# One block kernel, the expert stage: first expert result of a token written as a plain row with the residual, second one added, scatters by whole blocks

## Chip, cores and metric

The kernel runs on one core of a Trainium2 chip, in one launch. The time is device microseconds. The three timed runs of the kernel before took 1466.17, 1467.01 and 1469.45 us; the median is 1467.01 us. The profile was taken in another execution of the same program.

## The reference, cut to what matters

A decoder block on 1,024 tokens of 1,024 values, all float32: a gated linear attention branch and a differential attention branch, merged into `x`, and then a mixture of 32 experts of which each token uses two.

```python
x = x + gate1 * (merged @ w_out[l])
h2 = rms_norm(x, norm2_g[l]) * (1.0 + scale2) + shift2
y = hier_moe(h2, ...)          # two experts per token, of one group of eight
x = x + gate2 * y
# in hier_moe, for the rows xi of a block and its expert e:
(jax.nn.silu(xi @ w1[e]) * (xi @ w3[e])) @ w2[e]
yb = (yb * slot_w[:, None]).astype(h.dtype)
out = jnp.zeros((T + 1, D), h.dtype).at[slot_tok].add(yb)[:T]
```

## The kernel before, in words

**Stages.** The first two thirds of the span hold the modulation, projections, both branches and the merge. Then, tile by tile of 128 tokens, the kernel writes `x` after the branches (x1 below) to `out` in HBM, and x1 divided by its root mean square to `xn_rows`, both by SyncE (L550 and L552). VectorE picks two experts for each token and builds slot tables (L2727 to L2785). From about 939 us on, the expert stage runs.

**The expert stage** has 21 blocks of 128 slots (`NB`, L49). Block number n of the order of work holds four groups of 32 slots, each of one expert; `TURN[n]` (L51) is the block's column in the tables. The first three blocks (`NFB`) hold four experts fixed ahead of the routing. Slots that no token fills carry a row number past the last token, and the bounds check of the indirect DMA drops them.

**Work of one block.** GpSimd gathers its 128 rows from `xn_rows` (`gather`, L739, the DMA is L743). TensorE turns them (`rows_in`, L1392), VectorE and ScalarE scale them into `xT` (`rows_read`), TensorE multiplies with w1 and w3 (`up`, L1447; 128 matrix instructions of 32 columns), VectorE forms the product with the gate (`hidden`, L2794), TensorE turns it (`turn_hh`) and multiplies with w2 (`down`, L1483; 64 instructions). VectorE multiplies the result with the token's share and gate2 in one instruction over 1,024 values (`weighted`, L2801), and GpSimd adds it to `out` in HBM with an accumulating indirect DMA (`scatter`, L747, the DMA is L758).

**Order on TensorE** (L1534 to L1542), for each n from 3 on: `turn_hh(n-1)`, `up(n)`, `rows_in(n+1)`, `down(n-1)`. TensorE runs its queue in this order, so a wait in `rows_in` holds everything behind it.

**Order on GpSimd** (L774 to L779), for each n: first `gather(n+4)`, which waits until `rows_in(n+2)` has read the buffer (there are two `xg` buffers), and then `scatter(n)`, which waits for `weighted(n)` and, before each of its DMAs, for the landing of the scatter DMA before it. A token can stand twice in one block under two experts, and an accumulating DMA must not name a row twice. So most blocks are scattered in two pieces, one for each expert (`SEGS`, L78): 35 scatter DMAs for 21 blocks, whose pieces have 128 slots together. The shifted index columns of the second pieces come from `shifted_slots` (L1514, six small matrix instructions) and `segments` (L2787).

**Weights.** SyncE loads 2 MB for each of w1, w3 and w2 of each expert into ten buffers (L585 to L603). A load waits until the last user of its buffer is done.

**End.** The last block is merged by a matrix product (`same_rows`, `merged`) and scattered once.

Of the kernel before, what the change touches and what calls it, by code (L numbers as in the profile page):

```python
# [77 lines left out]
SEGS = []  # L78
for _b in range(NB):
    _q = QUADS[_b]  # L80
    SEGS.append([(0, P)] if max(_q) < len(FIXED) or _b == NB - 1 else
                [(G * _q.index(r), G * (_q.index(r) + _q.count(r))) for r in sorted(set(_q))])
SEG_END = [sum(len(x) for x in SEGS[:b + 1]) for b in range(NB)]
UO = NB % 2
XG_END = [(NB + 1) // 2, NB // 2]
# [14 lines left out]
cact_1 rows_tr mod1_ps mod1_done rope_step rope_arg rope_sin  # L100
# [7 lines left out]
alr_ones glr_mm glr_done gv_moved z_step g_done cum_mm dec_mm eb_done dec_done  # L108
# [6 lines left out]
ew_ld0 ew_ld1 ew_ld2 ew_ld3 ew_ld4 ew_ld5 ew_ld6 ew_ld7 ew_ld8 ew_ld9 tis_ready xg_ld0 xg_ld1 m_tr m_evd m_eva m1_mm m_silu m_hh m2_tr m_hhT m2_mm mg_in mg_mm m_wt m_y sc_done  # L115
ovf_ready
# [3 lines left out]
N_EARLY = 8  # L120
N_SMALL = 21


def build(nc, io, out):

    with ExitStack() as ctx:
# [7 lines left out]
        xh_ld, xg_ld = [s["xh_ld0"], s["xh_ld1"]], [s["xg_ld0"], s["xg_ld1"]]  # L134
# [5 lines left out]
        xn_rows = nc.dram_tensor("xn_rows", [T, D], F32, kind="Internal").ap()  # L140
        wr_rows = nc.dram_tensor("wr_rows", [D, NR], F32, kind="Internal").ap()
# [105 lines left out]
        seg_tok = R2[:, 7952:7952 + 3 * NB].bitcast(I32).rearrange("p (x b) -> p x b", x=3)  # L247
# [95 lines left out]
        same, spare = (R2[:, 2048 + 1024 * UO + P * x:2176 + 1024 * UO + P * x] for x in range(2))  # L343
        doubles, row_f, row_i = R2[:, 7872:7873], R2[:, 7873:7874], R2[:, 7874:7875].bitcast(I32)
        xg = [R2[:, 1024 * i:1024 * (i + 1)] for i in range(2)]
        xT = [R2[:, 2048 + 1024 * i:3072 + 1024 * i].rearrange("p (k t) -> p k t", k=KT) for i in range(2)]
# [28 lines left out]
        def _(sp_):  # L375
# [241 lines left out]
            e.wait_ge(s["sc_done"], 16 * SEG_END[NB - 1])  # L617
# [3 lines left out]
        def _(e):  # L621
# [37 lines left out]
            e.memset(alrT, 1.0).then_inc(s["alr_ones"], 1)  # L659
# [74 lines left out]
            e.memset(R2[:, 0:2048], 0.0).then_inc(s["mask0"], 1)  # L734
# [4 lines left out]
            def gather(n, u):  # L739
                rows_done = NA * P if n == 0 else T  # L740
                if n >= 2:
                    e.wait_ge(s["m_tr"], 2 * n)
                e.indirect_dma_start(xg[u], None, xn_rows[0:rows_done],  # L743
                                     bass.IndirectOffsetOnAxis(tab_tok[:, TURN[n]:TURN[n] + 1], 0),
                                     bounds_check=rows_done - 1, oob_is_err=False).then_inc(xg_ld[u], 16)

            def scatter(n, u):  # L747
                e.wait_ge(s["m_y"], n + 2 if n < NB - 1 else n + 3)
                for i, (p0, p1) in enumerate(SEGS[n]):
                    if SEG_END[n] - len(SEGS[n]) + i > 0:  # L750
                        e.wait_ge(s["sc_done"], 16 * (SEG_END[n] - len(SEGS[n]) + i))
                    v = TURN[n]
                    idx = tab_tok[0:p1, v:v + 1] if p0 == 0 else seg_tok[0:p1 - p0, p0 // G - 1, v:v + 1]
                    rows_out = yb[u][p0:p1, :]
                    if n == NB - 1:
                        e.wait_ge(s["mg_in"], 3)
                        idx, rows_out = row_i, xg[u]
                    e.indirect_dma_start(out, bass.IndirectOffsetOnAxis(idx, 0), rows_out, None,  # L758
                                         compute_op=ALU.add, bounds_check=T - 1, oob_is_err=False).then_inc(s["sc_done"], 16)
# [4 lines left out]
            gather(0, 0)  # L764
# [4 lines left out]
            gather(1, 1)  # L769
            e.wait_ge(s["tab_done"], 3)  # L770
            gather(2, 0)
            e.wait_ge(s["tab_done"], 5)
            gather(3, 1)
            for n in range(NB):  # L774
                if n + 4 < NB:
                    gather(n + 4, n % 2)
                if n == NFB:
                    e.wait_ge(s["tab_done"], 6)
                scatter(n, n % 2)  # L779
            e.wait_ge(s["ovf_ready"], 1)  # L780
            n_ov = e.value_load(ovf[0:1, MAXOV:MAXOV + 1], min_val=0, max_val=MAXOV)  # L781
            with e.If(n_ov > 0):
                with e.Fori(0, n_ov) as j:
# [4 lines left out]
                    e.indirect_dma_start(xg[UO], None, xn_rows,  # L788
                                         bass.IndirectOffsetOnAxis(tig[:, :], 0),
                                         bounds_check=T - 1, oob_is_err=False).then_inc(xg_ld[UO], 16)  # L790
                    wait_apart(e, (s["m_y"], NB + j + 3), (s["sc_done"], 16 * (SEG_END[NB - 1] + j)))
                    e.indirect_dma_start(out, bass.IndirectOffsetOnAxis(tis[:, :], 0), yb[UO], None,
                                         compute_op=ALU.add, bounds_check=T - 1, oob_is_err=False).then_inc(s["sc_done"], 16)
                    wait_apart(e, (s["sc_done"], 16 * (SEG_END[NB - 1] + j + 1)))
# [3 lines left out]
        def _(e):  # L798
# [593 lines left out]
            def rows_in(n, u, k):  # L1392
                e.wait_ge(xg_ld[u], 16 * (k + 1))
# [22 lines left out]
            rows_in(0, 0, 0)  # L1416
# [30 lines left out]
            def up(n, u):  # L1447
# [5 lines left out]
                for w in range(2):  # L1453
                    for k in range(KT):
# [7 lines left out]
                        for j, r in enumerate(q):  # L1462
                            last = mm(bank(2 + w)[G * j:G * (j + 1), :], xT[u][:, k, G * j:G * (j + 1)],
                                      ew_up[BUF[w, r]][:, k, :], k == 0, k == KT - 1)
# [49 lines left out]
            def shifted_slots():  # L1514
                e.wait_ge(s["tab_done"], 5)
                e.wait_ge(s["ovf_ready"], 1)
                for x in range(3):
                    last = mm(bank(5)[0:P - G * (x + 1), 96 + x * NB:96 + (x + 1) * NB], ident[:, G * (x + 1):P], tab_gap[:, 0:NB])
                last.then_inc(s["rt_sums_mm"], 1)

            up(0, 0)
            rank_rows()
            rows_in(1, 1, 0)
            turn_hh(0)
            up(1, 1)
            slot_tables(0)
            rows_in(2, 0, 1)
            turn_hh(1)
            up(2, 0)
            down(0)  # L1530
            rows_in(3, 1, 1)
            down(1)
            shifted_slots()
            for n in range(3, NB):  # L1534
                turn_hh(n - 1)
                up(n, n % 2)
# [3 lines left out]
                if n + 1 < NB:  # L1540
                    rows_in(n + 1, (n + 1) % 2, (n + 1) // 2)
# [8 lines left out]
            with e.If(n_ov > 0):  # L1550
                with e.Fori(0, n_ov) as j:
                    n = NB + j
                    rows_in(n, UO, XG_END[UO] + j)
# [3 lines left out]
                    for w in range(2):  # L1557
                        e.wait_ge(ew_ld[w], 16 * (LOADS[w] + j + 1))
                        for k in range(KT):
                            last = mm(bank(2 + w), xT[UO][:, k, :], ew_up[w][:, k, :], k == 0, k == KT - 1)  # L1560
# [12 lines left out]
        def _(e):  # L1573
# [73 lines left out]
            e.wait_ge(s["rope_arg"], 1)  # L1647
# [25 lines left out]
            e.wait_ge(s["alr_ones"], 1)  # L1673
# [189 lines left out]
            def rows_read_alone():  # L1863
                e.wait_ge(s["m_tr"], 3)
                for k in range(KT):
                    if k == 4:
                        e.wait_ge(s["m_tr"], 4)
                    act(xT[0][:, k, :], bank(k // 4)[:, (k % 4) * P:(k % 4 + 1) * P], ACT.Identity,
# [40 lines left out]
            def rows_read(n, u):  # L1909
                e.wait_ge(s["m_tr"], 2 * n + 4)  # L1910
                for k in range(4):
                    act(xT[u][:, 4 + k, :], bank(1)[:, k * P:(k + 1) * P], ACT.Identity,
# [14 lines left out]
            rows_read(1, 1)  # L1927
            hh_read(0)
            silu(1)
            rows_read(2, 0)  # L1930
            silu(2)
            hh_read(1)
            rows_read(3, 1)
            for n in range(3, NB):
                hh_read(n - 1)
                silu(n)
                if n + 1 < NB:
                    rows_read(n + 1, (n + 1) % 2)
            hh_read(NB - 1)
            e.wait_ge(s["mg_mm"], 2)  # L1940
            act(xg[(NB - 1) % 2][:, 0:512], bank(2), ACT.Copy).then_inc(s["m_y"], 1)
            e.wait_ge(s["ovf_ready"], 1)
            n_ov = e.value_load(ovf[0:1, MAXOV:MAXOV + 1], min_val=0, max_val=MAXOV)
            with e.If(n_ov > 0):
                with e.Fori(0, n_ov) as j:
                    rows_read(NB + j, UO)
# [5 lines left out]
        def _(e):  # L1952
# [151 lines left out]
            e.sem_inc(s["rope_arg"], 1)  # L2104
# [612 lines left out]
            def rows_read(n, u):  # L2717
                e.wait_ge(s["m_tr"], 2 * n + 3)
                for k in range(4):
                    tsc(xT[u][:, k, :], bank(0)[:, k * P:(k + 1) * P],  # L2720
# [36 lines left out]

            def onehots(k):
                c = slice(k * NT, (k + 1) * NT)
                if k == 1:  # L2760
                    e.wait_ge(s["rt_sums_mm"], 8)
                rt(tt(past, spread(dest[:, c].rearrange("p (c o) -> p c o", o=1), [P, NT, NB1]),
                      spread(starts.rearrange("p (o b) -> p o b", o=1), [P, NT, NB1]), ALU.is_ge))
# [7 lines left out]
                      spread(tok1_col[:, c].rearrange("p (c o) -> p c o", o=1), [P, NT, NBLK - NFB]), ALU.mult))  # L2771
# [3 lines left out]
            def tables():  # L2775
                e.wait_ge(s["rt_sums_mm"], 9)
                rt(v.tensor_copy(tab_w, bank(5)[:, 0:NBLK]))
                rt(v.tensor_copy(tok1, bank(5)[:, NBLK:2 * NBLK - NFB]))
                rt(stt(tok_pad, tok1, 0.0, pad1[:, NFB:NBLK], ALU.is_equal, ALU.mult))
# [7 lines left out]
            def segments():  # L2787
                e.wait_ge(s["rt_sums_mm"], 10)
                for x in range(3):
                    last = v.tensor_copy(seg_tok[0:P - G * (x + 1), x, :], bank(5)[0:P - G * (x + 1), 96 + x * NB:96 + (x + 1) * NB])  # L2790
                last.then_inc(s["tab_done"], 1)

# [93 lines left out]
```

## Time and profile before

| | |
|---|---|
| median of three runs | 1467.01 us |
| the profiled execution, its own time | 1471.46 us |
| its span, first to last instruction | 1469.4 us |
| around the span | 2.1 us |
| mean granted TensorE clock | 0.990 |
| TensorE busy | 1411.3 us (96%) |
| DMA traffic | 292.52 MB |

The profile's rows give, for each engine, when an instruction started, how long it took, how long the engine stood idle before it and what ended that wait. The slice view cuts the span into 40 equal pieces of 36.7 us; the window view gives busy times in stretches that the reader chooses; the queue view gives the packets, bytes and the share of the time of 16 DMA engines of each queue (q0 carries GpSimd's indirect DMAs, q1 SyncE's). Busy times of TensorE overlap by their pipelining. Each row is of one execution, and the clock is in tenths or hundredths of full speed.

### The profile page before, as it was taken

What the parts mean: (1) busy time and instruction counts of PE and PEld (TensorE: products, weight loads), DVE (VectorE), ACT (ScalarE), POOL (GpSimd) and SP (SyncE); (2) the same over time, 40 slices, a digit from 0 to 9 for tenths busy, and PEclk for the clock granted to TensorE, in tenths of its full rate; (3) what the DMA queues carried; (4) which work ended last, traced back from release to release, by engine and by line L of the source; (5) the groups of instructions that cost most, each with busy time, mean ns of one, the idle gap of its engine ahead of it and who ended that gap; (6) DMA issues with size and microseconds to landing.
All of it is one profiled execution on the core that took longest, in us unless ns stands there. A gap on an engine that the chain in (4) does not pass through costs nothing. (4 is left out here: it accounts for less than half of the span.)

```text
span 1469.4 us, 19869 instructions
## 1 busy us (share of the span) xinstructions
PE 1411.3 (96%) x7950; PEld 693.4 (47%) x7950; DVE 625.8 (43%) x1270; ACT 332.4 (23%) x667; POOL 108.1 (7%) x146
## 2 busy tenths in 40 slices
PE   6999999999999999999999999999998999899976
PEld 3544447888886565444444444443332333233322
DVE  4498444747465267653535555752110111011111
ACT  3523332233335453111111222311110111011100
POOL 2000000000000100000000002001121111111101
PEclk9999999999999999999999999999999999999998
DMA  9790200001112101112114752799999999999994
GB/s 356 259 370 0 67 0 1 29 29 29 29 29 58 29 1 43 44 29 58 29 29 172 292 223 86 250 374 404 416 409 413 409 409 409 410 411 407 404 400 146
DMA packets 79994, 292.52 MB, mean 199 GB/s; under 512 B 13115, under 2 KB 42009, under 8 KB 61217
## 3 DMA queue, kind: packets, MB, share of 16 engines
q1 hardware_dynamic: 73634, 274.51, 47.3%
q0 software_dynamic: 6272, 16.79, 4.5%
q8 instruction: 62, 1.02, 0.3%
q14 instruction: 26, 0.21, 0.0%
HBM read 276.95 MB, written 19.56 MB: 202 GB/s over the span
## 5 line engine op out<-in xcount | busy, mean ns | idle before, releaser
L800 PE MATMUL PS<-R 128*32 128x512 f32 (+4 forms) x3589 | 628.3, 570 | 32.1 <-DMA R<-in_expert_w 14.9
L800 PE MATMUL PS<-HT,R 128*32 128x512 f32 (+1 forms) x1496 | 403.7, 603 | 7.4 <-DMA HT<-in_expert_w 4.0
L800 PEld LDWEIGHTS PS<-R 128*32 128x32 f32 (+2 forms) x3589 | 229.6, 127 | 320.0 <-issue 292.3
L800 PEld LDWEIGHTS PS<-HT,R 128*32 128x32 f32 (+1 forms) x1496 | 145.6, 141 | 204.4 <-issue 202.9
L800 PE MATMUL PS<-R,HT 128*128 128x512 f32 (+1 forms) x672 | 236.6, 508 | 2.9 <-ACT R L1575 1.5
L1956 DVE TENSOR_TENSOR R<-R,PS 128x512 f32<-128x512 f32 (+1 forms) x85 | 65.0, 776 | 342.4 <-PE PS L800 342.3
L800 PEld LDWEIGHTS PS<-R,HT 128*128 128x128 f32 x672 | 126.2, 192 | 95.2 <-issue 83.8
L1575 ACT ACTIVATE R<-PS 128x512 f32<-128x512 f32 (+3 forms) x114 | 68.4, 611 | 450.6 <-PE PS L800 284.1
L800 PE MATMUL PS<-WK,R 128*32 128x512 f32 (+1 forms) x376 | 90.1, 603 | 0.0
L1964 DVE SCALAR_TENSOR_TENSOR R<-PS,R,gate 128x1024 f32<-128x1024 f32 (+1 forms) x22 | 27.2, 1235 | 127.5 <-PE PS L800 127.4
L1956 DVE TENSOR_TENSOR R<-R 128x256 f32<-128x256 f32 (+11 forms) x109 | 65.7, 625 | 18.2 <-PE PS L800 16.3
L758 POOL DMA_INDIRECT out_rows<-R x35 | 50.6, 1447 | 308.6 <-DVE R L1964 172.9
L1575 ACT ACTIVATE R<-PS,att_nm 128x128 f32<-128x128 f32 (+7 forms) x64 | 46.9, 737 | 108.8 <-DVE att_nm L1960 108.8
L1575 ACT ACTIVATE R<-PS,S,A 128x128 f32<-128x128 f32 x88 | 33.0, 458 | 158.9 <-PE PS L1397 158.9
L800 PE MATMUL PS<-R,WK 128*128 128x128 f32 (+2 forms) x352 | 63.4, 324 | 2.1 <-DVE R L1960 1.6
L1575 ACT ACTIVATE WK<-PS 128x512 f32<-128x512 f32 (+8 forms) x56 | 34.2, 610 | 116.2 <-PE PS L958 49.6
L800 PEld LDWEIGHTS PS<-R,WK 128*128 128x128 f32 x352 | 46.8, 191 | 16.3 <-issue 16.1
L1575 ACT ACTIVATE WK<-R 128x128 f32<-128x128 f32 (+2 forms) x56 | 34.2, 611 | 78.4 <-DVE R L1956 73.9
L2175 DVE TENSOR_REDUCE att_mx<-PS 128x2 f32<-128x256 f32 (+7 forms) x32 | 43.3, 1354 | 17.2 <-PE PS L800 16.9
L1964 DVE SCALAR_TENSOR_TENSOR R<-R,cact 128x2048 f32<-128x2048 f32 (+1 forms) x23 | 46.6, 2026 | 3.0 <-DMA R<-in_ada_w 0.6
L800 PE MATMUL PS<-R,gate 128*128 128x256 f32 (+1 forms) x224 | 47.1, 366 | 0.0
L800 PEld LDWEIGHTS PS<-R,gate 128*128 128x128 f32 x224 | 39.5, 190 | 6.4 <-issue 1.7
(275 smaller groups left out, 927.8 us busy)
## 6 DMA issues: line engine op xcount, KB each, us to landing
R<-in_expert_w SPq DMA_DIRECT2D x41, 2048.0 KB, 29.7
R<-in_expert_w SPq DMA_DIRECT2D x48, 1024.0 KB, 13.9
HT<-in_expert_w SPq DMA_DIRECT2D x14, 2048.0 KB, 31.0
R<-in_ada_w SPq DMA_DIRECT2D x16, 1024.0 KB, 5.1
HT<-in_expert_w SPq DMA_DIRECT2D x14, 1024.0 KB, 12.4
R<-in_w_in SPq DMA_DIRECT2D x24, 512.0 KB, 4.9
WK<-in_expert_w SPq DMA_DIRECT2D x5, 2048.0 KB
R<-in_ada_w SPq DMA_DIRECT2D x16, 512.0 KB, 10.7
```

What stands on the lines that cost most here:

```text
L758: e.indirect_dma_start(out, bass.IndirectOffsetOnAxis(idx, 0), rows_out, None, compute_op=ALU.add, bounds_check=T - 1, oob_is_err=False).t ...
L800: return nc.tensor.matmul(o, l, r, start=a, stop=z)
L1575: return nc.scalar.activation(o, i, f, **kw)
L1956: return v.tensor_tensor(o, a, b, op)
L1964: return v.scalar_tensor_tensor(out=o, in0=a, scalar=c, in1=b, op0=op0, op1=op1)
L2175: att(v.tensor_reduce(att_mx[:, i % 2, :], score_v[:, :, 0:(i + 1) * P], AX.X, ALU.max))
```

## The change

Out of `out` = x1 + first result + second result, the first of a token's two results (by order of blocks) is now written as a plain row that already holds x1, and only the second is added. The row x1 is made anew from the gathered row: `xn_rows` holds x1 divided by its root mean square, so the change keeps that divisor for each token (`sd_rows` in HBM, written by one DMA of 1,024 values of 4 bytes), gathers it for each block, and adds gathered row times divisor in `weighted`. Each block of 3 to 19 is scattered twice as a whole: once plainly with the firsts' rows (all other slots out of bounds), and once accumulating with the others. Blocks 0 to 2 and the last block stay accumulating, in one DMA each.

For that, `xg` has three buffers and `xT` one; `xg` of block n is read until `weighted(n)`, and `gather(n+3)` waits for that. On GpSimd's queue it stands behind `scatter_new(n)`. `firsts()` on VectorE finds which result is the first; the shifted index columns are gone.

```diff
+XB = [n % 3 for n in range(NB)]
+WITH_SD = range(NFB, NB - 1)
+SC_END = [sum(1 + (m in WITH_SD) for m in range(n + 1)) for n in range(NB)]
@@ SyncE
             store_x(NT - 1, 1)
+            e.dma_start(sd_rows.rearrange("(t p) o -> p (t o)", p=P), sd_col, allow_slow_non_contiguous=True).then_inc(s["sd_st"], 16)
@@ GpSimd
-            def gather(n, u):
+            def gather(n):
+                u, v = XB[n], TURN[n]
                 rows_done = NA * P if n == 0 else T
-                if n >= 2:
-                    e.wait_ge(s["m_tr"], 2 * n)
+                if n >= NFB + 3:
+                    e.wait_ge(s["m_y"], n - 1)
+                elif n >= 3:
+                    e.wait_ge(s["m_tr"], 2 * n - 2)
                 e.indirect_dma_start(xg[u], None, xn_rows[0:rows_done],
...
+                if n in WITH_SD:
+                    e.indirect_dma_start(sd_g[:, n % 4:n % 4 + 1], None, sd_rows,
+                                         bass.IndirectOffsetOnAxis(tab_tok[:, v:v + 1], 0),
+                                         bounds_check=T - 1, oob_is_err=False).then_inc(xg_ld[u], 16)
+            def scatter_add(n, idx, rows_out):
+                if SC_END[n] > 1:
+                    e.wait_ge(s["sc_done"], 16 * (SC_END[n] - 1))
+                e.indirect_dma_start(out, bass.IndirectOffsetOnAxis(idx, 0), rows_out, None,
+                                     compute_op=ALU.add, bounds_check=T - 1, oob_is_err=False).then_inc(s["sc_done"], 16)
+            def scatter_new(n, idx, rows_out):
+                e.wait_ge(s["sc_done"], 16 * SC_END[n - 1])
+                e.indirect_dma_start(out, bass.IndirectOffsetOnAxis(idx, 0), rows_out, None,
+                                     bounds_check=T - 1, oob_is_err=False).then_inc(s["sc_done"], 16)
...
-            gather(3, 1)
-            for n in range(NB):
-                if n + 4 < NB:
-                    gather(n + 4, n % 2)
-                if n == NFB:
-                    e.wait_ge(s["tab_done"], 6)
-                scatter(n, n % 2)
+            gather(3)
+            gather(4)
+            for n in range(NFB):
+                e.wait_ge(s["m_y"], n + 2)
+                scatter_add(n, tab_tok[:, TURN[n]:TURN[n] + 1], yb[n % 2])
+                if n == 0:
+                    gather(5)
+            e.wait_ge(s["tab_done"], 6)
+            for n in range(NFB, NB - 1):
+                c = TURN[n] - NFB
+                e.wait_ge(s["m_y"], n + 2)
+                scatter_new(n, idx_new[:, c:c + 1], yb[n % 2])
+                if n + 3 < NB:
+                    gather(n + 3)
+                scatter_add(n, idx_add[:, c:c + 1], yb[n % 2])
+            e.wait_ge(s["mg_in"], 3)
+            e.wait_ge(s["m_y"], NB + 2)
+            scatter_add(NB - 1, row_i, xg[XB[NB - 1]])
@@ TensorE
-            def shifted_slots():
...
-            shifted_slots()
@@ VectorE
             def normalised(t):
                 u = t % 2
                 e.wait_ge(s["x1_sd"], t + 1)
+                v.tensor_copy(sd_col[:, t:t + 1], stat[:, 3, u:u + 1])
...
+            def firsts():
+                for k in (1, 0):
+                    c = slice(k * NT, (k + 1) * NT)
+                    rt(tt(past, spread(dest[:, c].rearrange("p (c o) -> p c o", o=1), [P, NT, NB1]),
+                          spread(starts.rearrange("p (o b) -> p o b", o=1), [P, NT, NB1]), ALU.is_ge))
+                    rt(tt(d2[:, :, 0:NB1], past, spread(turn_step.rearrange("p (o b) -> p o b", o=1), [P, NT, NB1]), ALU.mult))
+                    rt(v.tensor_reduce(order_of[:, c], d2[:, :, 0:NB1], AX.X, ALU.add))
+                a, b = order_of[:, 0:NT], order_of[:, NT:2 * NT]
+                rt(tsc(first_of[:, 0:NT], b, 0.5, ALU.add, NB - 1.25, ALU.min))
+                rt(tsc(first_of[:, NT:2 * NT], a, NB - 1.25, ALU.min))
+                rt(tt(first_of, order_of, first_of, ALU.is_lt))
+                rt(stt(tok1_flag, first_of, FLAG, tok1_col, ALU.mult, ALU.add))
@@ VectorE, weighted(n, u)
                 e.wait_ge(s["m2_mm"], 2 * n + 3)
                 if n >= 2:
-                    e.wait_ge(s["sc_done"], 16 * SEG_END[n - 2])
-                stt(yb[u], bank(6, 2), tab_w[:, TURN[n]:TURN[n] + 1], gate[:, 1, :], ALU.mult, ALU.mult).then_inc(s["m_y"], 1)
+                    e.wait_ge(s["sc_done"], 16 * SC_END[n - 2])
...
+                c = TURN[n] - NFB
+                rt(tt(sd_first, sd_g[:, n % 4:n % 4 + 1], is_first[:, c:c + 1], ALU.mult))
+                rt(stt(yb[u], bank(6, 2), tab_w[:, TURN[n]:TURN[n] + 1], gate[:, 1, :], ALU.mult, ALU.mult))
+                y = yb[u].rearrange("p (q k) -> p q k", k=KT)
+                stt(y, xg[XB[n]].rearrange("p (k q) -> p q k", k=KT), sd_first, y, ALU.mult, ALU.add).then_inc(s["m_y"], 1)
...
             shares()
+            firsts()
             onehots(0)
...
-            segments()
+            scatter_rows()
```

`onehots(0)` loses its first instruction (moved into `firsts`), `tables()` gains two small instructions, and `scatter_rows()` has five small ones in place of the three of `segments()`. GpSimd fills a small table ahead of the stage. The semaphores `rope_arg` and `alr_ones` are folded into others.

## Rows read from the trace of the kernel before

**Rows 1.** Page, 40 slices of the span: busy tenths of TensorE and DMA.

```profile
PE   6999999999999999999999999999998999899976
...
DMA  9790200001112101112114752799999999999994
```

**Rows 2.** Windows of 22.5 us: busy us (instructions) of each engine, PEclk, DMA share, GB/s.

```profile
1054.00:1076.50 22.50, 22.50 (x207) 7.33 (x205) 3.55 (x7) 2.70 (x6) 3.94 (x3) 1.00 1.01 408
1099.00:1121.50 22.50, 16.71 (x138) 5.67 (x137) 1.73 (x2) 1.20 (x2) 2.85 (x2) 0.92 1.01 415
```

**Rows 3.** Timeline of TensorE: start, us, what, idle before it and its releaser.

```profile
1112.16 8.61 PE L800 MATMUL PS<-R 128*32 128x512 f32 x64 [4.07 <-DMA R<-in_expert_w]
...
1417.12 7.07 PE L800 MATMUL PS<-R 128*32 128x512 f32 x64 [2.29 <-DMA R<-in_expert_w]
...
1428.17 8.77 PE L800 MATMUL PS<-HT,R 128*32 128x512 f32 x64 [3.97 <-DMA HT<-in_expert_w]
...
1439.22 0.76 PE L800 MATMUL PS<-R 128*32 128x512 f32 x2 [1.86 <-DMA WK<-in_expert_w]
```

**Rows 4.** Timeline of VectorE: `weighted` of blocks 2 and 3.

```profile
1031.33 1.28 DVE L1964 SCALAR_TENSOR_TENSOR R<-PS,R,gate 128x1024 f32<-128x1024 f32 x1 [5.79 <-PE PS L800]
...
1053.81 1.28 DVE L1964 SCALAR_TENSOR_TENSOR R<-PS,R,gate 128x1024 f32<-128x1024 f32 x1 [5.78 <-PE PS L800]
```

**Rows 5.** Timeline of all engines around `weighted(17)`, `rows_in(20)` and `hidden(19)`.

```profile
1389.68 1.28 DVE L1964 SCALAR_TENSOR_TENSOR R<-PS,R,gate 128x1024 f32<-128x1024 f32 x1 [5.78 <-PE PS L800]
...
1391.76 1.57 POOL L758 DMA_INDIRECT out_rows<-R  x1 [13.53 <-DVE R L1964]
...
1404.01 1.09 PE L1397 MATMUL PS<-ident,R 128*128 128x128 f32 x8
1404.14 1.06 DVE L1956 TENSOR_TENSOR R<-R,PS 128x512 f32<-128x512 f32 x1 [13.17 <-PE PS L800]
```

**Rows 6.** Timeline of GpSimd: gathers L743 and scatters L758.

```profile
989.07 0.99 POOL L743 DMA_INDIRECT R<-xn_rows,R  x1 [0.30 <-issue]
1001.82 1.63 POOL L758 DMA_INDIRECT out_rows<-R  x1 [11.75 <-DVE R L1964]
1003.75 1.04 POOL L743 DMA_INDIRECT R<-xn_rows,R  x1 [0.31 <-issue]
...
1055.97 1.47 POOL L758 DMA_INDIRECT out_rows<-R  x1 [7.42 <-issue]
...
1416.37 1.41 POOL L758 DMA_INDIRECT out_rows<-R  x1 [23.04 <-DVE R L1964]
...
1450.11 1.41 POOL L758 DMA_INDIRECT out_rows<-R  x1 [22.59 <-DVE R L1964]
...
1461.16 1.57 POOL L758 DMA_INDIRECT out_rows<-R  x1 [4.04 <-issue]
```

**Rows 7.** Issue to landing: all gathers; the three of 987.78 (8.7), 989.07 (9.9), 1003.75 (11.0).

```profile
DMA to landing us min/median/max: 3.7/11.1/12.4
DMA to landing us min/median/max: 8.7/9.9/11.0
```

**Rows 8.** Queue view, packets, MB, share: 1122.7:1130.8 (a gather), 1131:1145 (scatter), 168.3:172 (small rows).

```profile
q0 software_dynamic: 97, 0.35, 10.5%
q0 software_dynamic: 190, 0.56, 18.9%
q1 hardware_dynamic: 1040, 0.15, 24.9%
```

**Rows 9.** Timeline of VectorE, `onehots(0)`: a 360-element form and the last, and TensorE's `slot_tables(0)`.

```profile
965.29 0.53 DVE L1956 TENSOR_TENSOR R<-R 128x360 f32<-128x360 f32 x1
969.05 0.53 DVE L1956 TENSOR_TENSOR R<-R,wts 128x352 f32<-128x352 f32 x1
971.83 2.02 PE L800 MATMUL PS<-R,gate 128*128 128x85 f32 x16
```

More of the change, by code:

```diff
@@ L77 @@
 HI_BASE = [160, 160, 160, 160, 32, 32, 256, 256, 80, 48]
[L78 to L85, printed above, removed]
+YO = NB % 2
+XB = [n % 3 for n in range(NB)]
+WITH_SD = range(NFB, NB - 1)
+XG_NO = [sum(16 + 16 * (m in WITH_SD) for m in range(n + 1) if XB[m] == XB[n]) for n in range(NB)]
+XO = XB[NB - 2]
+XG_OV = XG_NO[NB - 2]
+SC_END = [sum(1 + (m in WITH_SD) for m in range(n + 1)) for n in range(NB)]
+FLAG = 2.0 * T
 MAXOV = 23
@@ L342, in build @@
         ew_down = [x.rearrange("p (k n) -> p k n", k=4) for x in ew]
-        same, spare = (R2[:, 2048 + 1024 * UO + P * x:2176 + 1024 * UO + P * x] for x in range(2))
         doubles, row_f, row_i = R2[:, 7872:7873], R2[:, 7873:7874], R2[:, 7874:7875].bitcast(I32)
-        xg = [R2[:, 1024 * i:1024 * (i + 1)] for i in range(2)]
-        xT = [R2[:, 2048 + 1024 * i:3072 + 1024 * i].rearrange("p (k t) -> p k t", k=KT) for i in range(2)]
+        xg = [R2[:, c:c + 1024] for c in (0, 1024, 3072)]
+        xT = R2[:, 2048:3072].rearrange("p (k t) -> p k t", k=KT)
+        same, spare = (xg[XB[NB - 3]][:, P * x:P * (x + 1)] for x in range(2))
         yb = [R2[:, 4096 + 1024 * i:5120 + 1024 * i] for i in range(2)]
@@ L733, in _ @@
             e.tensor_copy(tok1_col, tok1_i[:, 0:2 * NT]).then_inc(s["mask0"], 1)
-            e.memset(R2[:, 0:2048], 0.0).then_inc(s["mask0"], 1)
+            e.memset(R2[:, 0:2048], 0.0)
+            e.memset(sd_g, 0.0)
+            at = {v: i for i, v in enumerate(TURN)}
+            for b in range(NBLK + 1):
+                filled = e.memset(turn_step[:, b:b + 1], float(at.get(b, b) - (at.get(b - 1, b - 1) if b else 0)))
+            filled.then_inc(s["mask0"], 1)
             e.wait_ge(s["mask0"], 10)
-            def gather(n, u):
+            def gather(n):
+                u, v = XB[n], TURN[n]
@@ L745, in gather @@
                                      bounds_check=rows_done - 1, oob_is_err=False).then_inc(xg_ld[u], 16)
[L747 to L759, printed above, removed]
+                if n in WITH_SD:
+                    e.indirect_dma_start(sd_g[:, n % 4:n % 4 + 1], None, sd_rows,
+                                         bass.IndirectOffsetOnAxis(tab_tok[:, v:v + 1], 0),
+                                         bounds_check=T - 1, oob_is_err=False).then_inc(xg_ld[u], 16)
@@ L763, in _ @@
             e.wait_ge(s["tab_done"], 1)
-            gather(0, 0)
+            gather(0)
             for u in range(2):
@@ L1415, in _ @@
             e.wait_ge(s["mo_gated"], 4 + 2 * (NT - 1))
-            rows_in(0, 0, 0)
+            rows_in(0, XB[0], XG_NO[0])
             turn_x1(NT - 1, 1, 1)
@@ L1512, in down @@
                         last.then_inc(s["m2_mm"], 1)
-            def shifted_slots():
[L1515 to L1521, printed above, removed]
+            up(0)
             rank_rows()
-            rows_in(1, 1, 0)
+            rows_in(1, XB[1], XG_NO[1])
             turn_hh(0)
-            up(1, 1)
+            up(1)
             slot_tables(0)
-            rows_in(2, 0, 1)
+            rows_in(2, XB[2], XG_NO[2])
             turn_hh(1)
-            up(2, 0)
+            up(2)
             down(0)
-            rows_in(3, 1, 1)
+            rows_in(3, XB[3], XG_NO[3])
             down(1)
-            shifted_slots()
             for n in range(3, NB):
                 turn_hh(n - 1)
-                up(n, n % 2)
+                up(n)
                 if n == NB - 1:
@@ L1540, in _ @@
                 if n + 1 < NB:
-                    rows_in(n + 1, (n + 1) % 2, (n + 1) // 2)
+                    rows_in(n + 1, XB[n + 1], XG_NO[n + 1])
                 down(n - 1)
@@ L2785, in tables, with scatter_rows @@
                 v.tensor_copy(ovf[:, :], ovf_f).then_inc(s["ovf_ready"], 1)
[L2787 to L2791, printed above, removed]
+            def scatter_rows():
+                rows_of = tab_gap[:, NFB:NB]
+                rt(stt(add_f, is_first, 2 * FLAG, rows_of, ALU.mult, ALU.add))
+                rt(stt(new_f, is_first, -2 * FLAG, rows_of, ALU.mult, ALU.add))
+                rt(tsc(new_f, new_f, 2 * FLAG, ALU.add))
+                v.tensor_copy(idx_add, add_f)
+                v.tensor_copy(idx_new, new_f).then_inc(s["tab_done"], 1)
             def hidden(n):
```

111 lines of the change are left out of this document (63 added, 48 removed).

## Prediction

> **What bounds the kernel now.** I read the slices first [rows 1]: from slice 26 on, the expert stage, TensorE and the DMA engines are both at nine tenths or more, so the two must be told apart inside. In a window without a wait TensorE is busy 22.50 of 22.50 us; in one with waits the DMA share is the same 1.01 and TensorE is busy 16.71 us at a clock of 0.92 [rows 2]. So TensorE sets the length of a quiet block and the weight transfers that of the others. The waits name the weights each time [rows 3]. A quiet block takes 1053.81 - 1031.33 = 22.48 us [rows 4]. From the first scatter of block 3 (1055.97) to that of block 18 (1416.37) are 15 blocks in 360.40 us [rows 6], 23.2 us over 15 x 22.48: that is waiting for weights and slow clock behind it. From there to block 19 (1450.11) it is 33.7 us, 11.3 over [rows 6], with waits of 2.29, 3.97 and 1.86 us in it [rows 3]. A long wait costs twice: after 4.07 and 3.97 us, 64 instructions of w2 or w1/w3 took 8.61 and 8.77 us, after 2.29 us 7.07 us [rows 3], a loss of 1.5 to 1.7 us.
>
> **What moves: the gather.** Before, a gather is issued when `rows_in` has freed its buffer, a block and a half ahead of its use. Now `gather(n+3)` waits for `weighted(n)`, which reads the buffer, and stands on GpSimd behind `scatter_new(n)`. TensorE needs it in `rows_in(n+3)`, behind `turn_hh(n+1)` and `up(n+2)` only. I count from the start of `weighted(n)`. `rows_in(n+3)` was ready to start 1404.01 - 1389.68 = 14.3 us later [rows 5]; that is the room. Into it must go:
> - `weighted` and the scatter's issue: today 1391.76 - 1389.68 = 2.08 us [rows 5]. Added are a one-column product, 0.2 us by choice (between nothing and the 0.53 us of a 360-element form [rows 9]), and a second pass over 1,024 values whose gathered operand is read with a stride of 128 values. Its ends are the 1.28 us of today's pass over as many values [rows 4] and twice the 1.06 us of `hidden`, 512 values with a stride on one side [rows 5]. I take 1.7, the middle, as neither row is nearer. The plain scatter is issued at 4.0 us (3.4 to 4.9).
> - From a scatter's issue to that of the gather behind it: 1003.75 - 1001.82 = 1.93 us [rows 6], so 5.9. The divisor's gather follows after a gather's 0.99 and the gap of 0.30 [rows 6], so at 7.2.
> - Landing. All gathers took 3.7 to 12.4 us, median 11.1 [rows 7]. The nearest row is the gather of 1003.75, issued 1.9 us behind a scatter under weight traffic, as the new one is: 11.0 us. I take 11.0 for the divisor's gather as well: it lands at 18.2 us. The ends are 8.7 and 12.4 [rows 7], so 15.9 to 19.6.
>
> TensorE stalls 18.2 - 14.3 = 3.9 us in each such block (1.6 to 5.3). The Trainium skill (SBUF — State Buffer, the note on SBUF cachelines) says that float32 read with a stride over 16 bytes pays for each new line. By that the second pass lies near its upper end, 2.1 us, and the stall is 0.4 us longer; the strided 1.06 us row points the same way.
>
> **How often.** `gather(6)` to `gather(20)` are issued this way: 15 blocks. A stall of 3.9 us is as long as those with the slow clock, so I add 1.5 us at first. A block then takes 22.48 + 3.9 + 1.5 = 27.9 us, while the transfers filled 360.40 / 15 = 24.0 us, so they get 4 us ahead in each block and the traffic beside the gather thins out. I let that happen after 7 blocks, and give the other 8 a landing between 8.7 and 11.0, a stall of 2.9 us and no slow clock. That is 7 x 5.4 + 8 x 2.9 = 61.0 us. How soon it thins is my weakest choice.
>
> **What goes.** The weights are then ahead, so the 23.2 us and the 11.3 us go too. What is late next is the gather itself.
>
> **Transfers.** By the routing of the inputs, counted from the reference, blocks 3 to 19 hold 1,730 rows, of which 806 become plain (3.3 MB) and 924 stay added. In the gather's window q0 took 10.5% of 8.1 us for 0.35 MB, 2.4 us of all 16 engines per MB [rows 8]. In the scatter's, 18.9% of 14 us is 2.65 us; less 0.2 for the 0.08 MB that the gather still had, 2.45 for 0.48 MB, 5.1 per MB. A plain write is not shown; between nothing and an added one I take the gather's. That frees 3.3 x 2.7 = 8.9 us. Added are 17 x 128 divisor rows and as many dropped slots, 4,352 small packets. 1,040 of them took 24.9% of 3.7 us [rows 8], so 3.9 us. Net 5.0 us freed (nothing to 13), at no worth while the gather is late. The one-time store of 1,024 small values on SyncE costs 1 us of engine time by the same row, beside other loads; nothing waits for it before the fourth gather.
>
> **The scatter chain.** The next plain scatter waits for the added one, and that for the plain one. Two landings of 12.4 us and two short gaps make 25.4 us, under 27.9: nothing, but it would bind a faster version.
>
> **Start.** `firsts` is six forms of 0.53 us and four small ones of 0.2, less the one moved: 3.5 us on VectorE. `onehots(0)` ended at 969.6 and `slot_tables(0)` began at 971.83 [rows 9], so 2.2 us are hidden and 1.3 is not. `tables` adds 0.4 before the third gather, `shifted_slots` takes 0.7 away; the copy in `normalised` is under 0.2 us per tile beside TensorE's work. Sum +1.0 (0 to +4).
>
> **End.** From block 19's first scatter to the last, 1461.16 - 1450.11 = 11.05 us pass, two landings in a row [rows 6]. The two are now of 128 slots, +0.8 each by choice (0 to 2), and begin 1.9 us later: +3.5.
>
> **Sum.** +61.0 - 23.2 - 11.3 + 1.0 + 3.5 = +31.0 us. The profiled execution, 1471.46 us with 2.1 outside its span, goes to 1502.5. The median lies 4.5 us lower, so 1498.0. With 2.5 us stalls throughout it is +7.5 (1474.5); with 5.3 and the slow clock throughout, +72 (1539).
>
> **Rivals.** (1) *The gather lands in time: faster.* Its place is `rows_in(n+3)`, and it decides at a landing of 7.1 us for the divisor's gather (14.3 - 7.2). For it speaks the 3.7 us of the fastest gather; against it that 8.7 is the least of the three in a busy stretch [rows 7]. The weights bind again: -5.0, and -1.5 for one slow stretch less, +3.5 at the end: 1464. If a plain write is much cheaper, down to 1456. The Trainium skill (DMA: Bandwidth & Descriptors, Anatomy of one DMA) gives 2.0 us plus bytes over 436 GB/s, an estimate of 3.2 us for 512 KB, and by that this rival holds. The 3.7 us agrees with it, the median of 11.1 does not.
>
> (2) *Half way.* Stalls near 2.0 us only replace what goes: 15 x 2.0 - 23.2 - 11.3 + 4.5 = 0: 1467.
>
> (3) *The indirect queue serves one after the other.* Scatter, gather and divisor's gather then don't overlap, and the gather lands a landing later: stalls of 12 and 1.5 us for 7 blocks, half that later. 7 x 13.5 + 8 x 6.5 - 30 = +116: 1583. Against it, the gather of 1003.75 took 11.0 us behind a scatter, no more than the median. For it, three in a row are not in the trace.
>
> (4) *Few results are firsts.* 806 of 1,730 rows are; the stall doesn't depend on it.
>
> **Chances.** The forecast 0.80, (1) 0.07, (2) 0.06, (3) 0.07. The forecast's own range is 1474 to 1539; 1470 to 1548 leaves out rival (1), nearly all of (3) and little else. About 0.2% is what a measurement of this kernel can tell from no change. Faster 0.07, same 0.05, slower 0.88.
>
> **What would show it.** Right: TensorE's waits in `rows_in`, 15 of them at 2 to 5 us, named for the indirect gathers; the plain scatter issued 4 us after `weighted` starts; blocks of 25 to 28 us; few waits for weights; a DMA share under 1.0 late in the stage. Wrong: gathers landing in 7 us, blocks still 24 us with weight waits, stalls over 7 us, or a second pass of VectorE over 2.2 us.

## The result, and the profile after

The change took 1547.93 us (median of six runs, 1542.46 to 1551.85) where the kernel before took 1467.25 us in the same comparison: a ratio of 1.0545, with a 95% interval of 1.0527 to 1.0563. That is 80.7 us slower. The forecast was 31.0 us slower. Sign and mechanism held, the size did not.

The page of the changed kernel, three lines of its 40 slices (now of 38.7 us); they answer to [rows 1].

```profile
PE   7999999999999999999999998997778698788896
PEclk9999999999999999999999999998889899889998
DMA  9771000101120011111048438999789977789992
```

In the expert stage neither TensorE nor the transfers are full any more, and the granted clock has dips. The next two views show why. Windows from one plain scatter to the next, blocks 3 to 7 (columns as in [rows 2]):

```profile
1062.10:1095.20 33.10, 25.10 (x212) 8.19 (x207) 5.93 (x8) 2.70 (x6) 4.74 (x5) 0.85 1.01 425
1095.20:1129.40 34.20, 25.02 (x212) 8.15 (x204) 5.96 (x8) 2.70 (x6) 4.72 (x5) 0.85 0.65 265
1129.40:1163.10 33.70, 25.36 (x211) 8.24 (x204) 5.94 (x8) 2.70 (x6) 4.66 (x4) 0.85 0.97 393
1163.10:1185.60 22.50, 22.50 (x212) 7.33 (x206) 5.81 (x8) 2.70 (x6) 4.70 (x5) 1.00 0.97 378
```

Three blocks take 33 to 34 us at a granted clock of 0.85, the fourth the quiet 22.5 us at 1.00. In one of the slow ones the transfers are at 0.65: SyncE waits there 18.7 us in a row for TensorE to free a weight buffer, so the transfers are ahead. TensorE's timeline names what it waits for, here in two blocks and in the quiet one (`rows_in` is L1427 now):

```profile
1147.63 1.97 PE L1427 MATMUL PS<-ident,R 128*128 128x128 f32 x8 [8.34 <-DMA sso<-sd_rows,R]
1149.53 9.04 PE L830 MATMUL PS<-HT,R 128*32 128x512 f32 x64
...
1172.96 1.09 PE L1427 MATMUL PS<-ident,R 128*128 128x128 f32 x8
...
1204.98 1.97 PE L1427 MATMUL PS<-ident,R 128*128 128x128 f32 x8 [9.46 <-DMA sso<-sd_rows,R]
```

All of it stands in `rows_in`. From block 3 on there are 13 such waits, no wait for weights is left, and they sum to the two rows below (waits by releaser: us in total, times, longest). In 12 of them the last to land is the divisor's gather. Behind each of the nine long ones the transposes take 1.97 us in place of 1.09, and where a row gives the 64 instructions behind them together, these take 7.64 to 9.04 us in place of 7.07.

```profile
PE PS L1427 <- DMA sso<-sd_rows,R: 79.3, 12, 9.5
...
PE PS L1427 <- DMA R<-xn_rows,R: 2.5, 1, 2.5
```

The way of one gather, by the timelines of VectorE and GpSimd (L776 is the plain scatter, L760 the row gather, L764 the divisor's gather, L771 the added scatter):

```profile
1158.65 0.16 DVE L1978 TENSOR_TENSOR stat<-sso,R 128x1 f32<-128x1 f32 x1 [8.49 <-PE PS L830]
...
1158.85 1.28 DVE L1986 SCALAR_TENSOR_TENSOR R<-PS,R,gate 128x1024 f32<-128x1024 f32 x1
...
1160.16 2.11 DVE L1986 SCALAR_TENSOR_TENSOR R<-R,stat 128x1024 f32<-128x1024 f32 x1
1163.10 1.01 POOL L776 DMA_INDIRECT out_rows<-R  x1 [20.51 <-DVE R L1986]
1164.41 1.04 POOL L760 DMA_INDIRECT R<-xn_rows,R  x1 [0.30 <-issue]
1165.76 1.03 POOL L764 DMA_INDIRECT sso<-sd_rows,R  x1 [0.30 <-issue]
1170.40 1.61 POOL L771 DMA_INDIRECT out_rows<-R  x1 [3.61 <-DMA out_rows<-R]
```

The plain scatter is issued 4.45 us after `weighted` begins (forecast 4.0), the divisor's gather at 7.1 (7.2). What is far off is the landing. Issue to landing, minimum, median and maximum, of the 7 row gathers (of 21) and then of the 6 divisor's gathers (of 17) whose landing the trace has:

```profile
DMA to landing us min/median/max: 5.3/12.7/15.3
DMA to landing us min/median/max: 9.4/14.6/16.7
```

The ends of the waits say it for the others: the nine long ones end 14.5 to 16.7 us after the divisor's gather was issued (1147.63 - 1132.03 = 15.6 us and 1204.98 - 1188.24 = 16.7 us, with the issues read on GpSimd's timeline).

**Where the 78.3 us between the spans are**, by the first scatter of a block [rows 6]: that of block 3 comes at 1062.13 in place of 1055.97 (+6.2); the 15 blocks to 1505.16 take 443.0 in place of 360.4 us (+82.6); the block to 1526.88 takes 21.7 in place of 33.7 (-12.0); from there to the end of the span it is 20.8 in place of 19.3 (+1.5). Of the 443.0 us, 15 x 22.48 = 337.2 are TensorE's own, 81.8 are the waits, and 24.0 are left. I put them down to the slow clock behind the waits: the quiet blocks leave nothing over.

### The profile page after: what moved, and what is told of

Its sections match the earlier page's. It is cut to its first block, busy times and chain, and to the rows that moved or that the text cites. A ratio compares the mean times of both kernels' runs of the same rounds, so it can differ in the third digit from the quotient of the medians.

```text
span 1547.7 us, 19996 instructions
## 1 busy us (share of the span) xinstructions
PE 1427.3 (92%) x7944; PEld 697.0 (45%) x7944; DVE 670.6 (43%) x1325; ACT 332.1 (21%) x667; POOL 127.2 (8%) x212
## 4 chain that ended last, share of the span: by engine, by line
PE 75%; DMA 13%; DVE 5%; issue 4%; POOL 1%; ACT 0%; SPq 0%; POOLq 0%; DVEq 0%; ACTq 0%
PE PS L830 71%; DMA sso<-sd_rows,R 11%; DVE R L1986 3%; PE PS L1427 2%; DMA R<-in_ada_w 1%; DMA R<-xn_rows,R 1%; PE PS L988 1%; POOL R L760 1%; DVE R L1978 0%; PE PS L1368 0%; PE PS L930 0%; ACT R L1597 0%; POOL out_rows L776 0%; PE PS L1202 0%; PE PS L1510 0%
## 5 line engine op out<-in xcount | busy, mean ns | idle before, releaser
L1427 PE MATMUL PS<-ident,R 128*128 128x128 f32 x168 | 32.0, 353 | 87.1 <-DMA sso<-sd_rows,R 79.3
L1427 PEld LDWEIGHTS PS<-ident,R 128*128 128x128 f32 x168 | 25.4, 181 | 103.2 <-DMA sso<-sd_rows,R 90.1
L1983 DVE TENSOR_SCALAR R<-PS,A,S 128x128 f32<-128x128 f32 x80 | 27.2, 403 | 87.0 <-PE PS L1427 87.0
## 6 DMA issues: line engine op xcount, KB each, us to landing
R<-in_expert_w SPq DMA_DIRECT2D x48, 1024.0 KB, 10.6
```

The source lines that it names most:

```text
L1983: return v.tensor_scalar(o, a, c1, c2, op0, op1)
```

## The experiments

Each was measured beside the kernel before on the same chip; the ratio is to that. TensorE, ScalarE and SyncE do the same work in all of them unless the text says so.

**1. Four buffers.** The whole change, the gather one block earlier, with its own wait moved down by one block. The fourth buffer is a free half of the `gate` tile.

```diff
-XB = [n % 3 for n in range(NB)]
+XB = [n % 4 for n in range(NB)]
...
-        xg = [R2[:, c:c + 1024] for c in (0, 1024, 3072)]
+        xg = [R2[:, c:c + 1024] for c in (0, 1024, 3072)] + [gate[:, 0, :]]
...
-                if n + 3 < NB:
-                    gather(n + 3)
+                if n + 4 < NB:
+                    gather(n + 4)
```

> The whole change, with a fourth buffer for gathered rows (the free half of the gate tile), so that the gather issued behind weighted(n) is that of block n+4, a block more ahead of its use. Late-gather theory: TensorE's waits in rows_in vanish, the blocks fall back to 22.5 to 24.5 us, and the time is 1458 to 1470 us, so nearly all of the 81 us is lateness. Scatter-chain rival (the plain scatter waits for the added one of the block before, that for the plain one; a landing of 11 to 13 us each): blocks stay at 25 us or more with no wait in rows_in, TensorE waits for weighted instead, 1480 to 1495 us.

Measured: 1466.12 us, ratio 0.9987 (0.9976 to 0.9999). The waits in `rows_in` from block 3 on are gone, weights are waited for again (9.8 and 4.6 us), and the 81 us with them. Divisor, second pass, plain writes and whole-block scatters are all still there; all that went is the lateness of the gather. The gathers themselves are no faster: their median landing is 14.8 us, the divisor's 15.5.

```profile
PE PS L830 <- DMA R<-in_expert_w: 9.8, 4, 4.0
PE PS L830 <- DMA HT<-in_expert_w: 4.6, 1, 4.6
```

The chain of scatters does fall behind: from 1061.97 to 1361.71 the plain scatters of 12 blocks follow each other by 25.0 us. It catches up in the last blocks, and block 19's is issued at 1443.48. Those 16 blocks take 381.5 us against 394.1 before [rows 6].

**2. No divisor's gather.** It isn't issued, so the plain rows lack x1.

```diff
-                if n in WITH_SD:
+                if False:
```

> The change without the gathers of the divisor: the plain rows then hold x1 wrongly scaled (the divisor column is zero, so they lack x1). If the third indirect DMA in a row is what made the landing 16 us where I had 11, the wait ends with the row gather, 14.3 us after its issue at most: stalls 3 us shorter, some 11 stalls, 1505 to 1520 us. If the time is set by the weight traffic alone and the divisor's gather rides along, under 1 us per stall: 1538 to 1548 us.

Measured: 1534.96 us, ratio 1.0453 (1.0435 to 1.0471), 13 us less than the change. Both expectations missed. The row gather alone now ends the waits, 14 times and 74.6 us in total against 81.8, and it landed 16.8 and 16.5 us after its issue in two blocks that stalled. So the third DMA in a row is a sixth of the loss and not its cause; a gather behind one scatter is nearly as late.

**3. Gathers ahead of the plain scatter.**

```diff
-                scatter_new(n, idx_new[:, c:c + 1], yb[n % 2])
                 if n + 3 < NB:
                     gather(n + 3)
+                scatter_new(n, idx_new[:, c:c + 1], yb[n % 2])
```

> The change with both gathers of block n+3 issued ahead of the plain scatter of block n. If the indirect queue serves DMAs one after the other, the gather no longer waits behind the scatter's 128 slots: its landing falls from 14.3 to some 11 us and it is issued 1.3 us earlier, stalls 4 to 5 us shorter, 1485 to 1505 us. If order on the queue does not matter, only the 1.3 us: 1530 to 1540 us.

Measured: 1488.93 us, ratio 1.0136 (1.0115 to 1.0157), 59 us less than the change. Landing of the row gathers:

```profile
DMA to landing us min/median/max: 8.5/10.7/11.0
```

The time lies in the first expected range (1485 to 1505 us). No row gather whose landing is on record took over 11.0 us. The swap is worth three quarters of the loss: the gather is issued 1.2 and 0.9 us sooner in the first two blocks (4.54 and 4.84 us after `weighted` begins, in place of 5.76), the median landing of the row gathers is 10.7 in place of 12.7 us, that of the divisor's 10.7 in place of 14.6. The stalls fall from 81.8 to 31.0 us, in ten waits, and the slow clock shrinks with them: the span is 59.0 us shorter, the waits are 50.8. So a gather lands later when it stands behind the scatter's slots.

**4. The kernel before, with only the place of the gather changed.**

```diff
+                    if i == 0 and late is not None:
+                        gather(late, late % 2)
...
-                if n + 4 < NB:
+                if n < 2:
                     gather(n + 4, n % 2)
...
-                scatter(n, n % 2)
+                scatter(n, n % 2, n + 3 if n >= NFB and n + 3 < NB else None)
```

> The kernel before with one part alone: the gather of block n+3 is issued behind the first scatter DMA of block n instead of ahead of weighted(n-1). Issue 2.1 + 1.9 us after weighted starts, landing 11.0 to 12.4 us: 15.0 to 16.4 against the 14.3 us of room, so stalls of 1 to 2 us, hidden for the greater part by the weight waits: 1465 to 1475 us. If lateness alone were most of the loss, whatever the second pass and the third DMA add, it is 1500 us or more.

Measured: 1497.0 us, ratio 1.0192 (1.017 to 1.0214), between the two expectations. No divisor, no second pass, no plain write, and still 28 us: my own value of 11.0 to 12.4 us for the landing is refuted here, in the kernel before. Behind a first piece of 64 slots the gathers of blocks 6, 8 and 10 landed after 14.3, 14.0 and 14.6 us.

**5. Weight loads in halves.** Same bytes, rows of 8 KB in place of 16 KB on the weight queue. `HALVED` names the loads that go as two of 1 MB. In both kernels these are the first ones and the last ones of the stage; here it is all of them.

```diff
-HALVED = set(BUF) - set(LATE[12:-14])
+HALVED = set(BUF)
```

> The whole change, with every 2 MB weight load split in two of 1 MB, so that a row of the weight queue is 8 KB in place of 16 KB; bytes, buffers and order stay. Turn theory (each packet of the indirect queue waits for a weight packet, so the time of a scatter and two gathers in a row grows with the weight packet): the gather and the divisor's gather land in 11 to 13 us in place of 14 to 17, stalls of 3 to 5 us, 1500 to 1520 us. Byte theory (the engines share by bytes, or the wait is latency): landing unchanged, 1535 to 1555 us.

Measured: 1501.23 us, ratio 1.0224 (1.0208 to 1.0241), 47 us less than the change, although experiment 8 shows that halving by itself costs 4 us. The waits in `rows_in` fall from 81.8 to 38.3 us. Landing of the row gathers and of the divisor's:

```profile
DMA to landing us min/median/max: 5.4/8.4/10.6
DMA to landing us min/median/max: 6.1/9.2/10.5
```

The byte theory, by which the landing stays, falls. The queue view gives the size of the packets. First the kernel before, 1001 to 1012 us, the stretch of the row that I had taken as nearest; then the changed kernel, 1096 to 1114; then this experiment, 1096 to 1110; last the changed kernel again, 1454 to 1466, where its own loads are the 1 MB ones (packets, MB, share):

```profile
q1 hardware_dynamic: 490, 3.56, 77.8%
q0 software_dynamic: 251, 0.65, 23.9%
```
```profile
q1 hardware_dynamic: 456, 6.59, 86.0%
q0 software_dynamic: 396, 0.84, 12.4%
```
```profile
q1 hardware_dynamic: 716, 5.20, 89.2%
q0 software_dynamic: 403, 0.61, 12.4%
```
```profile
q1 hardware_dynamic: 598, 4.38, 88.1%
q0 software_dynamic: 320, 0.54, 12.0%
```

A weight packet is 3.56 MB / 490 = 7.3 KB in the first, 14.5 KB in the second, 7.3 KB in the third and fourth. The two queues together fill the engines to 98% or more in each. In these stretches the gather behind a scatter landed after 11.0 us [rows 7], after 14.3 us, (1064.35 us, the block ahead of the third window) after 10.6 us, and after 9.9 us (the divisor's behind it 9.7). The fourth is of the same execution as the second. So the landing follows how the loads are cut. Smaller packets and more loads come together here; which of the two it is, no run separates. The Trainium skill (DMA: Bandwidth & Descriptors, Queues, rings and completion order) says that each engine goes round the queues that have work, a whole packet at a time, a packet being typically some 9 to 17 descriptors. The four stretches agree with turns of that kind; that a packet of the profile is such a packet, no run shows.

**6. Four buffers and halved loads.** The edits of experiments 1 and 5 together.

> Four buffers and split loads. Turn theory: the two scatters of a block, now 25 us one after the other, land in some 20 us, so the chain of scatters binds no longer and the freed transfer time shows: 1450 to 1462 us. Byte theory: as with four buffers alone, 1466 us.

Measured: 1472.78 us, ratio 1.0032 (1.0021 to 1.0044). The landings fell here too (the row gathers of blocks 7 and 11 took 10.5 and 10.0 us), but with four buffers nothing waits for them, and the loads pay for their halving. Neither expectation held, because both left out that price.

**7. Four buffers, all results added.** The same four DMAs in a block; the first scatter accumulates, and x1 is left out of it, since `out` holds it already.

```diff
-                rt(tt(sd_first, sd_g[:, n % 4:n % 4 + 1], is_first[:, c:c + 1], ALU.mult))
+                rt(tt(sd_first, sd_g[:, n % 4:n % 4 + 1], tab_gap[:, 0:1], ALU.mult))
...
-                                     bounds_check=T - 1, oob_is_err=False).then_inc(s["sc_done"], 16)
+                                     compute_op=ALU.add, bounds_check=T - 1, oob_is_err=False).then_inc(s["sc_done"], 16)
```

> Four buffers, with the first results added like the others (the divisor multiplied by zero, the scatter accumulating), so the same DMAs with no plain write. If a plain row is worth 2.7 us per MB of all engines, as I took it, the transfers are 8 to 9 us longer: 1472 to 1477 us against the 1466 us of four buffers. If a plain write costs as much as an added one, 1464 to 1468 us.

Measured: 1477.36 us, ratio 1.0055 (1.0041 to 1.0069), against 0.9987 of experiment 1: some 10 us, just above the first expectation. That is what the plain write is worth with its effects on the waits, beside my 8.9 us of transfer time. How much of it is transfer time is not shown: five blocks waited in `rows_in` again, 11.0 us in total, while the waits for weights fell from 14.4 to 9.3 us.

**8. The kernel before with halved loads.** The edit of experiment 5 alone.

> Control: the kernel before with split loads alone. The indirect DMAs land sooner but nothing waits for them, so turn and byte theory both say the same: 1463 to 1469 us, or up to 5 us less if the finer loads end some waits for weights earlier.

Measured: 1473.13 us, ratio 1.0029 (1.0017 to 1.0041), outside what I expected. Halving costs 4 us by itself. Which part of it, more packets or more issues, is not shown.

**9. Four buffers, both gathers behind both scatters.**

```diff
+                scatter_add(n, idx_add[:, c:c + 1], yb[n % 2])
                 if n + 4 < NB:
                     gather(n + 4)
-                scatter_add(n, idx_add[:, c:c + 1], yb[n % 2])
```

> Four buffers, with both gathers of block n+4 issued behind both scatters of block n. The added scatter then does not land behind two gathers. If the chain of the two scatters holds the block at 25 us and the order on the queue sets it, blocks fall to 24 us or less and the time to 1458 to 1463 us. If the whole of the four indirect DMAs of a block fills the queue's turns, order moves nothing: 1464 to 1470 us.

Measured: 1467.67 us, ratio 1.0001 (0.999 to 1.0012). The order moved nothing. The scatters lag as before (25.0 us a block from 1062.45 to 1287.09), and now seven gathers are late again, by 13.0 us in total.

**10. Four buffers, no divisor's gathers** (the edits of experiments 1 and 2; the plain rows lack x1).

> Four buffers without the divisor's gathers (the plain rows then lack x1). One indirect DMA in four goes, with 144 packets per block. Turn theory: the two scatters of a block land in 22 to 23 us, blocks are bound by weights again with 5 to 9 us of freed transfers: 1455 to 1462 us. If the small gather rides along: 1464 to 1468 us.

Measured: 1464.11 us, ratio 0.9971 (0.996 to 0.9981), at the lower edge of the second expectation. With the gather in time, the 17 small gathers cost some 2 us together, and the two intervals overlap (0.9976 to 0.9999 with them).

**11. The second pass without its stride** (x1 then stands in the wrong columns).

```diff
-                y = yb[u].rearrange("p (q k) -> p q k", k=KT)
-                stt(y, xg[XB[n]].rearrange("p (k q) -> p q k", k=KT), sd_first, y, ALU.mult, ALU.add).then_inc(s["m_y"], 1)
+                y = yb[u]
+                stt(y, xg[XB[n]], sd_first, y, ALU.mult, ALU.add).then_inc(s["m_y"], 1)
```

> The change, with the second pass of weighted reading the gathered row and the result in the same plain order (the values of x1 then stand in the wrong columns). If the pass of 2.1 us falls to that of an unstrided one, 1.3 us, each of the 11 or so late gathers is issued 0.8 us sooner and the stalls shrink by as much: 9 to 13 us less than the change, 1533 to 1540 us. If stride costs nothing, 1542 to 1552 us.

Measured: 1539.44 us, ratio 1.0492 (1.0465 to 1.0518), 8 us less than the change, in the range expected for a stride that costs. The pass takes 1.28 us in place of 2.11:

```profile
1059.44 1.28 DVE L1986 SCALAR_TENSOR_TENSOR R<-R,stat 128x1024 f32<-128x1024 f32 x1
```

The stride costs 0.83 us. The Trainium skill (SBUF — State Buffer, the note on SBUF cachelines) charges float32 for a stride over 16 bytes; the stride here is 512 bytes, and 2.11 against 1.28 us agrees.

**12. Four buffers, the divisor's store later.** The start was 3.8 us worse than the 2.4 us of the longer `weighted` explain, and this execution had been 2.9 us ahead at the last transposes of the row stage (934.07 in place of 936.95 us), so 6.7 us went there. The changed kernel's timelines and the queue view of 941.9 to 951 us:

```profile
939.39 0.57 SPq L577 DMA_DIRECT2D sd_rows<-sso  x1
```
```profile
q1 hardware_dynamic: 1394, 1.46, 99.3%
```
```profile
959.07 1.97 PE L1427 MATMUL PS<-ident,R 128*128 128x128 f32 x8 [5.38 <-DMA R<-xn_rows,R]
```

The packets fill 99.3% of the engines' time for 9 us and move 1.46 MB. At the gather's 2.4 us per MB [rows 8] that is 3.5 us; the other 5.4 us I put down to the 1,024 writes of 4 bytes, an estimate of 85 ns each on one engine. `gather(1)` comes late, and TensorE waits 5.38 us, in a place where it had not waited. This version moves the store on SyncE's queue.

```diff
             store_x(NT - 1, 1)
-            e.dma_start(sd_rows.rearrange("(t p) o -> p (t o)", p=P), sd_col, allow_slow_non_contiguous=True).then_inc(s["sd_st"], 16)
...
             e.wait_ge(xg_ld[1], 16)
             load_ew(0, 3, FIXED[3])
+            e.dma_start(sd_rows.rearrange("(t p) o -> p (t o)", p=P), sd_col, allow_slow_non_contiguous=True).then_inc(s["sd_st"], 16)
```

> Four buffers, with the store of the 1,024 divisors moved on SyncE's queue from behind the last row store to behind the landing of gather(1). Theory: in the change and in the version with four buffers this store fills the DMA engines for some 9 us while only 1.5 MB pass, gather(1) is late by it and TensorE waits 3.9 to 5.4 us in rows_in(1) with a slow clock behind; moved, that wait goes and the store falls into a stretch whose transfers have gaps: 1459 to 1463 us against 1466 with four buffers. Rival: the expert stage is bound by the weight transfers, so the same 5 us of engine time cost as much later: 1464 to 1468 us.

Measured: 1464.09 us, ratio 0.9973 (0.9963 to 0.9984), against 0.9987 (0.9976 to 0.9999) of experiment 1. `rows_in(1)` starts without a wait and the first plain scatter comes at 1057.49 in place of 1061.97. Of those 4.5 us the end shows about 2, and the intervals overlap: the time lies at the lower edge of the rival's range, and the rival, that the engine time is paid later, holds for the greater part. It is the fastest version that leaves nothing out, about 4 us faster than the kernel before.

## Why the prediction was right in kind and wrong in size

- **What moves: the gather.** Right. The place (`rows_in`), the 15 blocks in which it can happen and its worth as the whole loss were as written; experiment 1 shows it by taking only the lateness away. The room was 14.3 us, and the scatter and the divisor's gather were issued at 4.5 and 7.1 us (4.0 and 7.2 forecast).
- **Landing.** This is the step that failed. I took 11.0 us "for the divisor's gather as well", from the gather of 1003.75, and called it the nearest row because it was issued behind a scatter under weight traffic, as the new one is. It was far in another thing: the loads beside it were the 1 MB ones, with packets of 7.3 KB; in most of the stage they are of 2 MB, with 14.5 KB. The landing was 14.6 us at the median and up to 16.7, above my upper end of 12.4. With waits of 7.2 to 9.5 us in nine blocks, where I had allowed 5.3 at most, the term of 61.0 us measured 81.8 + 24.0 = 105.8. "Stalls over 7 us" was my own sign of being wrong. [rows 7] is also thinner than I took it for: the gather of 989.07 has no landing on record, and the 9.9 is the middle of 8.7 and 11.0.
- **The third rival** (queue one after the other) had 0.07 and stalls of 12 us. Experiments 3 and 4 show that a gather does land later behind a scatter's slots, by some 2 to 4 us and not by a whole landing. My argument against it leaned on the same row of 1003.75.
- **Slow clock.** I took 1.5 us, for 7 blocks. Nine waits were of 7.2 to 9.5 us and four of 1.9 to 2.5. Of the 24.0 us, 1.7 stand in the block of the last short wait, whose transposes took 1.49 us; 22.3 over the nine is 2.5 each. The transposes behind a long one took 0.9 us longer, the 64 instructions up to 2.0.
- **How often.** I had 15 waits, with the traffic thinning out once, after 7 blocks. There are 13, and two things that I did not have set their size. The traffic thins and thickens: where the weight queue had 61 to 73% of the engines while the gathers ran, two blocks have no wait and one has 2.1 us. And the last loads are the 1 MB ones: the last three waits are of 1.9 to 2.5 us, at packets of 7.2 to 7.3 KB, though the engines are as full as in the slow blocks.
- **What goes.** Right: no wait for weights is left, and the block to number 19 lost 12.0 us (11.3 forecast).
- **Second pass.** 2.11 us, my upper end, where I had taken 1.7. The Trainium skill (SBUF — State Buffer, the note on SBUF cachelines) says that strided float32 pays for each new line, and 2.11 us agrees. The whole stride is worth 8 us in experiment 11.
- **Scatter chain.** Two landings and two gaps were to make 25.4 us and bind only a faster version; with four buffers the scatters followed each other by 25.0 us.
- **Transfers.** 8.9 us for plain rows, against some 10 measured with the waits. The divisor's gathers cost some 2 us (experiment 10); the dropped slots were not measured alone. But the store of 1,024 small values was mis-sized: I priced it at 1 us and said that nothing waits for it; by my estimate it took 5.4 us of all engines, and TensorE waited for `gather(1)` behind it. The row that I priced it with is of reads of 144 bytes.
- **Start and end.** `firsts` took 4.2 us less 0.6 moved (3.5 forecast). The start was +6.7 us against +1.0, the store's wait for the greater part. The end was as forecast: +1.5 and the 2.4 us of `weighted`, against +3.5.
- **Range.** 1547.93 us lies at its very edge, 1548, and that it lies inside is luck: with my longest stall throughout I had 1539, and nine stalls were longer than that one. The interval of the landing was too narrow, and no other term makes up for it.

## What to carry to other kernels

When a transfer's issue moves behind other work, subtract its landing from the room that is left, and take the landing from a row that has the same traffic beside it, size of the other queue's loads and packets included, and not only the same order of issues. A buffer freed by the last reader of a longer chain wants one buffer more: here the fourth one turned 81 us lost into some 2 us won. Between DMAs of one queue, issue first the one that somebody waits for.

## What the runs showed of the hardware beyond that

- A row gather of 128 slots behind a scatter, beside full weight traffic, landed after 11.0, 10.6 or 9.9 us with 1 MB loads (packets of 7.3 KB) and after 14.3 us with 2 MB loads (14.5 KB).
- A store of 1,024 values of 4 bytes to HBM took an estimated 85 ns of one engine for each value (experiment 12); 1,040 packets of some 144 bytes took 14 ns each ([rows 8]: 24.9% of 3.7 us, 16 engines).
- In the changed kernel GpSimd spent 1.01 to 1.03 us on issuing a plain scatter of 128 slots and 1.56 to 1.62 us on an accumulating one.
- Splitting 2 MB loads into 1 MB ones made the kernel before 0.3% slower (1.0029, 1.0017 to 1.0041).
